# Reordering the front of a one-layer encoder block: load order, modulation sums, gate pieces and the first two tiles

## The diff under test

x is issued by SyncE ahead of all w_ada chunks (before, ScalarE issued it behind five row loads), and the three row loads that SyncE issued go to ScalarE. The last w_ada chunk is added in two halves, and each half of `acc[0]` is transposed by eight TensorE transposes and summed along the rows by VectorE, in place of 32 matmul instructions that give 16 columns. The gate pieces of the first gate are issued by GpSimd in place of SyncE. The split of the first weight chunk comes after the first `htmp`, transposes use six PSUM banks, and the first two x tiles take each k step one after the other.

```diff
         def _(sp):
-            sp.dma_start(rows[R_CONVW:...], conv_w...)      # and b_rg_a, b_rg_x: now issued by ScalarE
+            sp.dma_start(xt[:, :, :], x_tok).then_inc(x_in, 16)
             for n, it in enumerate(STREAM):
...
                 sp.dma_start(dst, src).then_inc(chunk_in[n % RS], 16)
-                if n == KT + RS - 1:
-                    load_gate_weights(sp, 0)
...
+            g.memset(xrp[:, 0:CONV - 1], 0.0).then_inc(xrp_zero, 1)
             pool.wait_ge(mod_done, 1)
...
             pool.wait_ge(tr_done, KT)
             g.memset(gw[:, 0, :, :], 0.0).then_inc(gw_zero, 1)
+            load_gate_weights(pool, 0)
             pool.wait_ge(hT_done, KT)
             g.memset(gw[:, 1, :, :], 0.0).then_inc(gw_zero, 1)
-            g.memset(xrp[:, 0:CONV - 1], 0.0).then_inc(gw_zero, 1)
             load_gate_weights(pool, 1)
...
-            act.dma_start(xt[:, :, :], x_tok).then_inc(x_in, 16)
...
+                c0 = 0
+                if q == KT - 1:
+                    c0 = D
+                    v.scalar_tensor_tensor(out=acc[part][:, 0:D], in0=raw[n % RS][:, 0:D], scalar=scol[:, k:k + 1],
+                                           in1=acc[part][:, 0:D], op0=ALU.mult, op1=ALU.add).then_inc(acc_half, 1)
+                v.scalar_tensor_tensor(out=acc[part][:, c0:CH], in0=raw[n % RS][:, c0:CH], scalar=scol[:, k:k + 1],
+                                       in1=acc[part][:, c0:CH], op0=ALU.mult, op1=ALU.add).then_inc(ada_used, 1)
...
-            advance(0)
+            dve.wait_ge(shift_ps, 1)
+            v.tensor_reduce(modc[:, 0, :], ps[:, 0:2, :].rearrange("p b (c k) -> p (b c) k", k=P), AX_X, ALU.add)
             dve.wait_ge(mod_ps, 1)
-            link(v.tensor_copy(modc[:, 0, :], ps[:, 6, 0:KT]))
-            link(v.tensor_scalar(modc[:, 1, :], ps[:, 6, KT:2 * KT], 1.0, None, ALU.add))
-            v.tensor_tensor(modc[:, 1, :], modc[:, 1, :], cols[:, R_GPM:R_GPM + KT], ALU.mult).then_inc(mod_done, 1)
+            link(v.tensor_reduce(modc[:, 1, :], ps[:, 6:8, :].rearrange("p b (c k) -> p (b c) k", k=P), AX_X, ALU.add))
+            v.scalar_tensor_tensor(out=modc[:, 1, :], in0=modc[:, 1, :], scalar=1.0, in1=cols[:, R_GPM:R_GPM + KT],
+                                   op0=ALU.add, op1=ALU.mult).then_inc(mod_done, 1)
             dve.wait_ge(mod_done, 1)
             for k in range(KT + 1):
+                if k == 1:
+                    advance(0)
...
-                if k == 3:
-                    pe.wait_ge(ada_used, KT)
-                    for c in range(2 * KT):
-                        last = mm(ps[:, 6, c:c + 1], acc[0][:, c * P:(c + 1) * P], ones[:, 0:1], start=True, stop=True)
-                    last.then_inc(mod_ps, 1)
+            def turn_sums(bank0, c0):
+                for c in range(KT):
+                    last = nc.tensor.transpose(ps[:, bank0 + c // 4, (c % 4) * P:(c % 4 + 1) * P], acc[0][:, (c0 + c) * P:(c0 + c + 1) * P], ident[:, :])
+                return last
+
+            for k in range(4):
+                transpose_x(k)
+            pe.wait_ge(acc_half, 1)
+            turn_sums(0, 0).then_inc(shift_ps, 1)
+            pe.wait_ge(ada_used, KT)
+            turn_sums(6, KT).then_inc(mod_ps, 1)
+            pe.wait_ge(mod_done, 1)
+            transpose_x(4)
+            transpose_x(5)
+            pe.wait_ge(htmp_done, 1)
+            transpose_x(6)
+
+            def x_tiles_first():
+                parts = chunk(W_RNN)
+                for k in range(KT):
+                    if k == 1:
+                        pe.wait_ge(htmp_done, 2)
+                        transpose_x(7)
+                    pe.wait_ge(hT_done, k + 1)
+                    for m in range(2):
+                        for q, (xa, wa) in enumerate(PARTS):
+                            wk = parts[wa].rearrange("p (k n) -> p k n", k=KT)
+                            last = mm(ps[:, m, :], wk[:, k, m * P:(m + 1) * P], hT[xa][:, k, :], start=k == 0 and q == 0, stop=k == KT - 1 and q == 2)
+                        if k == KT - 1:
+                            last.then_inc(chunk_used if m else x_ps, 1)
```

More of the change, by code:

```diff
@@ L433, in hybrid_block @@
         mod_ps = sem("mod_ps")
+        xrp_zero = sem("xrp_zero")
+        acc_half = sem("acc_half")
+        shift_ps = sem("shift_ps")
         mod_done = sem("mod_done")
@@ L577, in proj_bank, with h_bank @@
             return (2, 4)[t // 2 % 2] + t % 2
+        def h_bank(k):
+            return 2 + k % 6
         def q_bank(t):
@@ L617, in _ @@
         def _(sp):
-            sp.dma_start(rows[R_CONVW:R_CONVW + CONV * MT, :], a["conv_w"][0].rearrange("j (r c) -> (j r) c", c=P)).then_inc(rows_in, 16)
-            for r0, name in ((R_BA, "b_rg_a"), (R_BX, "b_rg_x")):
-                sp.dma_start(rows[r0:r0 + MT, :], a[name][0].rearrange("b j -> (b j)").rearrange("(r c) -> r c", c=P)).then_inc(rows_in, 16)
+            sp.dma_start(xt[:, :, :], x_tok).then_inc(x_in, 16)
             for n, it in enumerate(STREAM):
@@ L823, in _ @@
                 act.dma_start(rows[r0:r0 + sz, :], a[name].rearrange("o (r c) -> (o r) c", c=P)).then_inc(rows_in, 16)
-            act.dma_start(xt[:, :, :], x_tok).then_inc(x_in, 16)
+            act.dma_start(rows[R_CONVW:R_CONVW + CONV * MT, :], a["conv_w"][0].rearrange("j (r c) -> (j r) c", c=P)).then_inc(rows_in, 16)
+            for r0, name in ((R_BA, "b_rg_a"), (R_BX, "b_rg_x")):
+                act.dma_start(rows[r0:r0 + MT, :], a[name][0].rearrange("b j -> (b j)").rearrange("(r c) -> r c", c=P)).then_inc(rows_in, 16)
             act.wait_ge(cols_done, 1)
@@ L1212, in adaln_sum @@
                     dve.wait_ge(ada_used, q)
-                v.scalar_tensor_tensor(out=acc[part][:, :], in0=raw[n % RS][:, :], scalar=scol[:, k:k + 1],
-                                       in1=acc[part][:, :], op0=ALU.mult, op1=ALU.add).then_inc(ada_used, 1)
+                c0 = 0
[5 more added lines that the diff above has]
+                                       in1=acc[part][:, c0:CH], op0=ALU.mult, op1=ALU.add).then_inc(ada_used, 1)
             def advance(w):
@@ L1266, in _ @@
                         dve.wait_ge(hT_done, k - 1)
-                    v.tensor_scalar(htmp[:, k % 2, :], ps[:, 2 + k % 4, :], modc[:, 1, k:k + 1], modc[:, 0, k:k + 1],
+                    v.tensor_scalar(htmp[:, k % 2, :], ps[:, h_bank(k), :], modc[:, 1, k:k + 1], modc[:, 0, k:k + 1],
                                     ALU.mult, ALU.add).then_inc(htmp_done, 1)
@@ L1277, in conv @@
                 if m == 0:
-                    dve.wait_ge(gw_zero, 3)
+                    dve.wait_ge(xrp_zero, 1)
                 dve.wait_ge(xrp_done, m + 1)
@@ L1788, in chunk, with feature_major @@
                 return hi[hi_slot(w)][:, 0:c], lo[n % RS][:, 0:c]
-            def feature_major(bank, parts, c0, acts, k0, kn, start, stop, ready=None):
+            def feature_major(bank, parts, c0, acts, k0, kn, start, stop):
                 for k in range(kn):
-                    if ready is not None:
-                        pe.wait_ge(ready, k + 1)
                     for q, (xa, wa) in enumerate(PARTS):
@@ L1805, in _, with transpose_x @@
             pe.wait_ge(xn_done, TT)
-            for k in range(KT):
-                if k >= 4:
-                    pe.wait_ge(htmp_done, k - 3)
+            def transpose_x(k):
                 for i in range(TT):
-                    last = nc.tensor.transpose(ps[:, 2 + k % 4, i * P:(i + 1) * P], xt[:, i, k * P:(k + 1) * P], ident[:, :])
+                    last = nc.tensor.transpose(ps[:, h_bank(k), i * P:(i + 1) * P], xt[:, i, k * P:(k + 1) * P], ident[:, :])
                 last.then_inc(tr_done, 1)
-                if k == 3:
-                    pe.wait_ge(ada_used, KT)
-                    for c in range(2 * KT):
-                        last = mm(ps[:, 6, c:c + 1], acc[0][:, c * P:(c + 1) * P], ones[:, 0:1], start=True, stop=True)
-                    last.then_inc(mod_ps, 1)
+            def turn_sums(bank0, c0):
[26 more added lines that the diff above has]
+                            last.then_inc(chunk_used if m else x_ps, 1)
             def x_tiles(j):
@@ L1821, in x_tiles @@
                 for m in (2 * j, 2 * j + 1):
-                    if m >= 2:
-                        pe.wait_ge(xrp_done, m - 1)
-                    last = feature_major(m % 2, parts, (m % 2) * P, hT, 0, KT, True, True, hT_done if m == 0 else None)
+                    pe.wait_ge(xrp_done, m - 1)
+                    last = feature_major(m % 2, parts, (m % 2) * P, hT, 0, KT, True, True)
                     last.then_inc(chunk_used if m % 2 else x_ps, 1)
@@ L1846, in branch_gate @@
                 branch_gate_tile(2 * p + 1)
-            x_tiles(0)
+            x_tiles_first()
             g_tile(0)
```

## What the kernel has to compute

```python
mod = jax.nn.silu(c) @ w_ada[l] + b_ada[l]          # (1, 6*1024)
shift_m, scale_m, gate_m, shift_f, scale_f, gate_f = [t[:, None, :] for t in jnp.split(mod, N_MOD, axis=-1)]

h = _rmsnorm(x, g_pre_mix[l]) * (1 + scale_m) + shift_m      # x: (1, 512, 1024)
q, k, v, xr, gr = jnp.split(h @ w_in[l], splits, axis=-1)    # xr, gr: 1280 columns each
...
xc = _causal_conv(xr, conv_w[l], conv_b[l])
rnn = _rg_lru(xc, w_rg_a[l], b_rg_a[l], w_rg_x[l], b_rg_x[l], rg_lambda[l]) * jax.nn.gelu(gr)
...
x = x + gate_m * _rmsnorm(mixed, g_post_mix[l])
h = _rmsnorm(x, g_pre_ffn[l]) * (1 + scale_f) + shift_f
y = _moe(h, w_router[l], b_router[l], w_e1[l], b_e1[l], w_e2[l], b_e2[l])   # top 4 of 32 experts
x = x + gate_f * _rmsnorm(y, g_post_ffn[l])
```

## Where the time went without the edit

| what | us |
|---|---|
| median of 3 runs | 1868.07 |
| the profiled execution, its time | 1865.61 |
| its span | 1863.9 |
| TensorE matmul busy | 1677.9 (90%) |
| VectorE busy | 1386.0 (74%) |
| ScalarE busy | 1048.5 (56%) |
| GpSimd busy | 303.3 (16%) |

### Its profile

The page is one execution under the profiler, slowest core; times in us unless marked ns, Lnnn a source line. Parts: engine busy times, 40 slices in busy tenths (PEclk is TensorE's granted clock), DMA queues, the critical chain, the costliest instruction groups (busy, mean ns, idle before and its releaser), DMA issues.

```text
span 1863.9 us, 21055 instructions
## 1 busy us (share of the span) xinstructions
PE 1677.9 (90%) x6959; PEld 1241.7 (67%) x6959; DVE 1386.0 (74%) x1228; ACT 1048.5 (56%) x1037; POOL 303.3 (16%) x282
## 2 busy tenths in 40 slices
PE   1899999988897568999999999999999999999872
PEld 1667678876676556777767777777776777777640
DVE  5778755765553757888898898898889889888626
ACT  2246732455521315776687677677667757766511
POOL 0400000100000010231321322223142132322010
PEclk9899999998999569999999999999999999999985
DMA  8434145221136337999999999999999999999535
GB/s 316 131 136 136 51 143 202 93 72 46 46 135 224 147 142 287 392 400 392 406 407 388 389 418 384 383 412 393 378 401 399 382 378 415 380 375 404 203 143 227
DMA packets 113857, 519.83 MB, mean 279 GB/s; under 512 B 17555, under 2 KB 50675, under 8 KB 59507
## 3 DMA queue, kind: packets, MB, share of 16 engines
q1 hardware_dynamic: 98970, 491.34, 67.3%
q0 software_dynamic: 9568, 17.23, 2.7%
q10 hardware_dynamic: 5272, 10.67, 1.6%
HBM read 514.46 MB, written 19.66 MB: 287 GB/s over the span
## 4 chain that ended last, share of the span: by engine, by line
PE 63%; DVE 15%; issue 9%; ACT 8%; DMA 3%; SPq 1%; POOL 0%; DVEq 0%; POOLq 0%; ACTq 0%
PE ps L2064 28%; PE ps L2080 13%; PE ps L1797 9%; DVE lo L1649 7%; PE ps L1982 2%; PE ps L1997 2%; PE ps L2036 2%; ACT hi L1075 2%; ACT hi L846 1%; DMA xt<-x_dram 1%; PE ps L2051 1%; PE ps L1864 1%; PE ps L1911 1%; PE ps L2044 1%; DVE gmin L1682 1%
## 5 line engine op out<-in xcount | busy, mean ns | idle before, releaser
L1649 DVE TENSOR_TENSOR lo<-raw,hi 128x2048 fp32r<-128x2048 f32 x318 | 716.7, 2286 | 155.0 <-ACT hi L1075 155.0
L1075 ACT ACTIVATE hi<-raw 128x2048 fp32r<-128x2048 f32 x318 | 596.8, 1911 | 231.3 <-PE ps L2064 217.0
L1797 PE MATMUL ps<-hT,hi 128*128 128x512 f32 x720 | 240.6, 409 | 15.9 <-DVE qbd L1416 8.1
L2064 PE MATMUL ps<-hi,x_a 128*128 128x512 f32 x864 | 243.0, 411 | 0.0
L742 POOL TENSOR_TENSOR ticks<-eps 128x1 f32<-128x1 f32 x100 | 78.5, 785 | 740.6 <-ACT ysb L1112 716.2
L2064 PEld LDWEIGHTS ps<-hi,x_a 128*128 128x128 f32 x864 | 162.3, 191 | 42.3 <-issue 9.4
L1797 PEld LDWEIGHTS ps<-hT,hi 128*128 128x128 f32 x720 | 138.7, 193 | 54.6 <-issue 15.9
L1797 PE MATMUL ps<-hT,lo 128*128 128x512 f32 x360 | 142.9, 397 | 0.0
L2064 PE MATMUL ps<-hi,x_b 128*128 128x512 f32 x480 | 137.1, 407 | 3.9 <-DVE lo L1649 2.8
L2080 PE MATMUL ps<-raw,a 128*128 128x512 f32 x288 | 129.4, 592 | 0.0
L2064 PE MATMUL ps<-raw,x 128*128 128x512 f32 x288 | 129.4, 592 | 0.0
(11 more groups left out here) (325 smaller groups left out, 2510.0 us busy)
## 6 DMA issues: line engine op xcount, KB each, us to landing
raw<-w_e_dram SPq DMA_DIRECT2D x396, 1024.0 KB, 8.8
raw<-w_ada_dram SPq DMA_DIRECT2D x24, 1024.0 KB, 6.8
raw<-w_in_dram SPq DMA_DIRECT2D x15, 1024.0 KB, 5.6
raw<-w_merge_gate_dram SPq DMA_DIRECT2D x8, 1024.0 KB, 5.3
yk<-yk_d SPq DMA_DIRECT2D x4, 2048.0 KB, 14.5
raw<-w_branch_rnn_dram SPq DMA_DIRECT2D x8, 640.0 KB, 4.8
raw<-w_branch_attn_dram SPq DMA_DIRECT2D x4, 1024.0 KB, 5.0
raw<-w_out_dram SPq DMA_DIRECT2D x4, 1024.0 KB, 4.8
```

The costliest lines, as they stand in the source:

```text
L1075: s.activation(hi[u.slot(i)][:, :], raw[i][:, :], ACT.Copy).then_inc(hi_done, 1)
L1649: v.tensor_tensor(lo[i][:, :], raw[i][:, :], hi[u.slot(i)][:, :].bitcast(F32), ALU.subtract).then_inc(split_done, 1)
L1797: last = mm(ps[:, bank, :], wk[:, k, c0:c0 + P], acts[xa][:, k0 + k, :], start=start and k == 0 and q == 0, stop=stop and k == kn - 1 and ...
L2064: last = mm(ps[:, q, :], x_, w[:, q * 512:(q + 1) * 512], start=False, stop=i == M1 - 1, skip_group_check=True)
```

## Forecast, written ahead of the run

The front was taken as a serial chain starving TensorE, with VectorE the limit once x comes first. Gains of 7, 3 and 2.3 to 2.7 us and earlier weights, partly lost, left about 11.5 us: 1856.6 us, range 1851.5 to 1862.5.

## On the chip

The kernel needs nearly the same time, 0.2% less.

The changed kernel takes 1866.31 us (median of 12 runs, 1862.86 to 1867.94); the kernel before takes 1868.61 us in its 12 runs (1865.95 to 1871.15). The ratio is 0.998, with a 95% interval of 0.9972 to 0.9987: faster by about 2.3 us, where 11.5 were forecast. The profiled run took 1866.76 us, with a span of 1864.5 us.

The account below looks back on a forecast made before the run.

Parts of the forecast that it names:

- the 14.7 us of issuing: Front, kernel before: SyncE spends 14.7 us issuing gate pieces while the next weights wait, so the second x pair starts at 84.5.
- x first, modulation sums bounded by VectorE, transposes instead of column sums: Front: x lands near 9 us, VectorE's sums and scaling end near 34, winning 7 us; transposes and row sums win another 3.
- Sharing k steps and the earlier issue of the next weights win that back and more: the second x pair starts near 70: First x and gelu tiles: these outweigh some 3 us of TensorE idling during VectorE's gelu weights work; second x pair near 70.
- The gates' first tanh near 90.5: After the fourth weight chunk, ScalarE, VectorE and softplus: the gates' first tanh moves from 101.95 to near 90.5 us.
- From there the work shifts as a whole: Everything after the gates' first tanh comes earlier by the same amount, about 11.5 us less.
- The gate pieces late on GpSimd, named as the way to a slower kernel: GpSimd's 40 gate pieces come after 98 us instead of near 76, TensorE waits cold: about 1872 us; chance of slower 0.03.

Follow-up runs that it names:

- both moves: The changed kernel with the sink and frequency loads moved into the recurrent stage and VectorE's softplus chain moved ahead of the third and fourth chunks' splits: 1862.77 us, ratio 0.9967.

## Afterwards

### Why the prediction was wrong

**The main cause.** The gain was forecast at 11.5 us and came out at 2.3. The x tiles of the recurrent branch come in pairs, with one weight chunk for each. The weight chunk of the second x pair, issued 16 us earlier than before, took 16.8 us to land, held up by ScalarE's loads of 4-byte elements (sinks and frequencies), which went out at 53 to 56 us, just ahead of it. In the kernel before, SyncE was issuing gate pieces while these loads drained, and its chunk, issued at 72.68 us, about when the last of them landed, took 7.5 us. The trace of that kernel already has a sign of it: in 66 to 69 us, with the small loads in flight, its DMA engines moved 2 GB/s, and three of SyncE's gate pieces took 1.35 to 1.90 us to issue where others took 0.43. So part of the 14.7 us of issuing was probably the same hold-up; that kernel was not run with the small loads moved. With these three loads alone moved to a place where no weights are urgent, the chunk landed in 6.7 us, and the third x pair ended at 115.5 us instead of 123.1 (125.5 before the change). That is a lead of 9.9 us instead of 2.4, and 8.5 us were still there at the first expert load. Of these 7.5 us, 6.4 come with the late chunk, as the second x pair ended at 84.0 us instead of 90.4; most of the rest is the third x pair, which took 12.6 us instead of 13.8. With the gate pieces left out instead, the chunk still took 14.1 us, so they are not what held it; but they too cost the front time, as the third x pair then ended at 116.8 us. Nearly as large as the late chunk is a second cost, told below: 5.8 us between the end of the second gelu pair and that of the third x pair, from VectorE being behind and TensorE's clock falling. That these costs make up the lost lead is shown in single traces; the medians of the runs with the small loads moved, 1863.4 us, show only part of it.

**x first, modulation sums bounded by VectorE, transposes instead of column sums: right.** The forecast had the sums end near 34 us and the shift and scale done some 10 us earlier. The sums ended at 35.3, and the first modulated tile began at 39.3 instead of 49.0, a gain of 9.7 us. The sixteen transposes took 3.69 us on the chain, and each of the two row sums 1.2. The one delay is at the start: the last of the row loads, now all issued by ScalarE, went out at 3.94 us and landed 6.43 us later, and VectorE began its sums at 12.96 instead of 11 to 12.

**"Sharing k steps and the earlier issue of the next weights win that back and more: the second x pair starts near 70": the step that failed.** The shared k steps did their part: the first two x tiles were done at 56.7 us, and the gelu pair at 69.5 (9.3 us earlier than before, where 9.5 were forecast; the idle time ahead of it was 1.6 us and not 3). So the second x pair could have started near 70, and with the small loads moved it did start at 71.2. The early issue of its weights did not help as counted: the forecast gave the small loads no cost. It took the time from issue to landing as it stood before, and did not ask what else would be in flight at the new time. The flight was 16.8 us instead of 7.5, and the pair started at 77.8, after 8.3 us in which TensorE was idle.

**"The gates' first tanh near 90.5": wrong by 3.9 us**, at 94.4, as the fourth chunk, issued while the third was still in flight, took 11.9 us. With the small loads moved it took 5.8 and the tanh came at 88.1; with the gate pieces left out it took 7.1 and the tanh came at 91.0.

**"From there the work shifts as a whole": wrong.** The lead was 7.6 us at the gates' first tanh and 2.4 at the end of the third x pair. Before the change the tanh waited for TensorE, and by then VectorE had done the convolutions, the gelu products and a modulation sum. Now the tanh is early and VectorE is behind: from the tanh to the split of the next chunk 12.5 us pass instead of 10.0, the modulation sum's 2.3 us among them. TensorE waits 4.6 us instead of 1.4, and its clock, at full before the wait, is granted at 0.50, the lower of its levels of 1.2 and 2.4 GHz, in 108 to 114 us; the pair takes 13.8 us instead of 11.2. Two runs show both parts. With VectorE's softplus chain moved into its idle time the pair started 2.6 us earlier, took 11.2 us and ended at 117.9. With the wait filled by 20 spare matmuls it took 11.2 us and ended at 119.6. With the small loads moved the wait was still 4.7 us and the pair took 12.6. So even with the weights in time the lead would have shrunk here, from 14.5 us to 9.9, where the forecast had it hold at 11.5.

**The gate pieces late on GpSimd, named as the way to a slower kernel: did not happen.** GpSimd had issued the last piece at 75.9 us, and TensorE took up the gates' matmuls right behind the second x pair, which ended at 90.4.

**How the small loads hold the weights.** In 57 to 63 us 13 packets of the weights moved beside 827 of ScalarE's queue, while the DMA engines were idle for six sevenths of the time; with the three loads elsewhere it was 1093 in the same stretch. The Trainium skill, page "DMA: Bandwidth & Descriptors", section "Issuing engines are not separate DMA queues", says that transfers started by different engines run on the same 16 DMA engines and interleave. The runs agree that loads of the two engines are not independent: moving ScalarE's changed the flight of SyncE's from 16.8 to 6.7 us. The same page's section "Queues, rings and completion order" says that each engine takes turns between queues packet by packet. By that rule the weights would have moved in turn with the small packets; the measurement, with the weights all but standing, does not fit a fair turn, and it decides. Where the small loads keep the others waiting, in the making of descriptors or elsewhere, no run here shows.

**What stays open.** The whole time resolves these steps badly: the changed kernel's runs spread over 5 us, and with the small loads moved over 7. The end of the third x pair and the first expert load are read from one trace each. The 9.9 and 8.5 us of lead are measured there, while by the medians that kernel is 2.9 us shorter than the changed one (1.7 by the ratios to the kernel before), with overlapping intervals, and its traced run was its fastest. In the attention stage (427 to 513 us) the kernel with the softplus chain moved lost 3.3 us of its lead, with a granted clock of 0.83 that the changed kernel did not have there, and two other kernels, one with both moves and one without gate pieces, lost as much; whether such drops explain the spread of the others was not tried.

### What to carry to other kernels

When a change lets a load be issued earlier, look up which transfers of every queue are in flight at the new time, and count packets as well as bytes: three loads of about 4.5 KB in all, in 4-byte elements, held a 1 MB load back by 10 us, and by 7 us again when they were put just ahead of another. A lead is kept only as far as the next engine that was idle while it waited: check what that engine still has in its queue at the earlier time. And a stall can cost TensorE its clock on top of the wait: here 2.6 us after a wait of 4.6, and nothing after one of 1.4.

### What the runs showed of the hardware that was not expected

Small loads of one queue kept another queue's large loads nearly still without keeping the DMA engines busy: 24 GB/s and 13 weight packets in 57 to 63 us, against 275 GB/s and 1093 packets in the same stretch with the small loads elsewhere. A second case is the gate weight chunk issued at 240.4 us behind the same small loads, 12.0 us in flight instead of 5.1.

VectorE's first convolution step, a product and sum with one tensor input in SBUF, stood still while GpSimd ran a memset. In the changed kernel's timeline, VectorE first and then GpSimd:

```profile
58.19 0.54 DVE L1294 TENSOR_SCALAR xc<-xrp,cols 128x512 f32<-128x512 f32 x1
...
61.81 2.98 DVE L1294 TENSOR_SCALAR xc<-xrp,cols 128x512 f32<-128x512 f32 x1 [0.73 <-ACT xrp L873]
```
```profile
61.61 2.90 POOL L724 MEMSET gw<- 128x3328 f32 x1
```

The same operation takes 0.54 us alone and 2.98 beside the memset, and ends 0.3 us after it (61.61 + 2.90 = 64.51, 61.81 + 2.98 = 64.79). The products of two tensor inputs beside such a memset in the kernel before took their usual 2.35 us. The Trainium skill, page "SBUF — State Buffer", section "Terms", describes the port pair that the two engines share as an exclusive lock, in which "the loser **fully blocks**, it doesn't share bandwidth"; by that rule the step waits for the memset to end, and the trace agrees. In two other runs, the kernel with both moves and the one with TensorE's wait filled, the same operation took 5.25 us. It too ended 0.3 us after the memset, but it began 2.1 us before the memset did, while GpSimd was issuing its last gate pieces. So the memset alone does not explain it, and how much of it belongs to those issues no run here separates.
